# All gathered expert rows of a layer as two half rows an index, in place of the first 92

**Trace summary.** One profiled execution on the slowest core, in us unless ns is written; L12 is line 12 of the kernel. 1 busy time (PEld: TensorE's weight loads), 2 busy tenths in 40 slices (PEclk: granted clock), 3 DMA queues, 4 the chain that ended last, 5 costly groups with the idle time before them and its releaser, 6 DMA issues. The chain is left out here.

```text
span 3651.5 us, 63184 instructions
## 1 busy us (share of the span) xinstructions
PE 3544.0 (97%) x26568; PEld 3262.1 (89%) x26568; DVE 2423.2 (66%) x4155; ACT 425.8 (12%) x1016; POOL 1246.7 (34%) x956
## 2 busy tenths in 40 slices
PE   7999999999999999999979999999999999999998
PEld 6778885999999999999967788859999999999998
DVE  7986853894698555455479868538936985554554
ACT  1014311110111000000010143111101110000000
POOL 3520000033333365555336100001333333656764
PEclk9999999999999999999999999999999999999999
DMA  5341114599999999999744401146999999999996
GB/s 173 126 145 39 36 59 121 205 407 413 405 413 413 394 401 393 394 389 390 294 139 138 147 25 41 59 128 227 408 414 397 414 409 394 411 398 395 402 386 263
DMA packets 316856, 1023.04 MB, mean 280 GB/s; under 512 B 60407, under 2 KB 171383, under 8 KB 231607
## 3 DMA queue, kind: packets, MB, share of 16 engines
q0 software_dynamic: 123264, 616.47, 42.4%
q1 hardware_dynamic: 193312, 402.53, 30.1%
HBM read 1105.05 MB, written 2.10 MB: 303 GB/s over the span
## 5 line engine op out<-in xcount | busy, mean ns | idle before, releaser
L1961 PEld LDWEIGHTS bank<-ex_W,ex_tile 128*128 128x128 f32 x8192 | 1061.1, 190 | 33.9 <-DMA ex_tile<-in_peer_v,ex_wanted 26.5
L1961 PE MATMUL bank<-ex_W,ex_tile 128*128 128x152 f32 x8192 | 1075.0, 293 | 16.3 <-DMA ex_tile<-in_peer_v,ex_wanted 15.8
L1882 PE MATMUL bank<-ycT,ex_tile 128*128 128x152 f32 x8192 | 1075.7, 293 | 0.0
L1882 PEld LDWEIGHTS bank<-ycT,ex_tile 128*128 128x128 f32 x8192 | 1063.3, 190 | 0.6
L1821 POOL DMA_INDIRECT ex_row<-in_peer_u,ex_rows_half x256 | 269.5, 1053 | 1496.0 <-DVE ex_rows L2126 507.7
L2182 DVE CUSTOM_DVE_ANT_0 ex_row<-ex_row,ex_h_wide 128x2048 f32<-128x2048 f32 x208 | 476.4, 2293 | 346.7 <-DMA ex_row<-in_peer_u,ex_rows_half 173.1
L2190 DVE SCALAR_TENSOR_TENSOR ex_sums<-ex_row,ex_weight,ex_sums 128x2048 f32<-128x2048 f32 x140 | 329.2, 2352 | 277.1 <-DMA ex_row<-in_peer_v,ex_rows 193.9
L1832 POOL DMA_INDIRECT ex_tile<-in_peer_v,ex_wanted x256 | 420.9, 1644 | 218.1 <-PE bank L1961 160.5
L480 PE MATMUL pj_bank<-pj_hT,pj_piece 128*128 128x256 f32 x2048 | 455.2, 382 | 4.2 <-DVE pj_hT L833 4.2
L480 PEld LDWEIGHTS pj_bank<-pj_hT,pj_piece 128*128 128x128 f32 x2048 | 388.1, 191 | 70.2 <-issue 14.0
L2190 DVE SCALAR_TENSOR_TENSOR ex_h_wide<-ex_row,ex_weight,ex_h_wide 128x2048 f32<-128x2048 f32 x62 | 145.9, 2353 | 133.6 <-DMA ex_row<-in_peer_v,ex_rows 133.6
(11 more groups left out here) (412 smaller groups left out, 3414.9 us busy)
## 6 DMA issues: line engine op xcount, KB each, us to landing
ex_tile<-in_peer_uT SPq DMA_DIRECT2D x256, 1024.0 KB, 8.6
pj_piece<-in_w_in SPq DMA_DIRECT2D x32, 2048.0 KB, 8.9
arena<-in_w_out SPq DMA_DIRECT2D x20, 1024.0 KB, 5.1
query_w<-in_peer_w_query SPq DMA_DIRECT2D x16, 1024.0 KB, 6.3
rw_low_rank<-in_w_out SPq DMA_DIRECT2D x12, 512.0 KB, 3.5
ex_row<-in_peer_u,ex_rows_half POOLq DMA_INDIRECT x256, 11.3
ex_tile<-in_peer_v,ex_wanted POOLq DMA_INDIRECT x256, 10.0
rw_chunk<-in_w_out SPq DMA_DIRECT2D x6, 512.0 KB, 3.9
```

The lines of the kernel that those rows point to most:

```text
L1882: mm = mmul(o, ring[:, j % SLOTS, k * P:k * P + P], hT[k // 4][:, k % 4, 0:DENSE], start=(k == 0), stop=(k == KT - 1))
L1961: mm = mmul(bank[:, at_, lo:lo + DENSE], ring[:, i % SLOTS, m * P:m * P + P], W[:, j, :], start=(j == 0 and m % 3 == 0), stop=(j == TILES ...
```

**Starting point.**

| | before |
|---|---|
| median of 3 runs | 3666.21 us (3663.05 to 3668.19) |
| profiled execution, its own time | 3653.3 us |
| its span, granted clock | 3651.5 us, 0.995 |
| TensorE matmul / weight load busy | 3544.0 us (97%) / 3262.1 us (89%) |
| VectorE, GpSimd, ScalarE busy | 2423.2, 1246.7, 425.8 us |
| gather queue (q0): packets, MB, share of 16 engines | 123264, 616.47, 42.4% |
| DMA, mean over the span | 280 GB/s |

**Task.**

```python
def peer_ffn(h, w_query, sub_keys, expert_u, expert_v):
    ...
        idx = jnp.take_along_axis(cand_i, pos, axis=-1)
        gate = jax.nn.softmax(top_s, axis=-1)
        u = jnp.take(expert_u, idx, axis=0)
        act = jax.nn.gelu(jnp.einsum('chkd,cd->chk', u, xc, preferred_element_type=jnp.float32),
                          approximate=False)
        vsel = jnp.take(expert_v, idx, axis=0)
        return jnp.einsum('chk,chkd->cd', (gate * act).astype(xc.dtype), vsel)
```

**Modification.** Rows 92 to 207 of a layer are also fetched as two indirect DMAs of 4 KB an index, one for each half of the row, with indices 2r and 2r+1 into the table seen as half rows. The index arrays for it are made for all three sets of tokens (12 and 2 small VectorE instructions a layer, in place of 10 and 1); the array of whole-row indices goes, and the counts of the semaphores follow. The bytes, the order of the gathers, the ring and the arithmetic stay.

```diff
 def landed(n):
-    return sum(16 if i >= rows_ahead(0) else 32 for i in range(n % RING, n + 1, RING))
+    return sum(32 for i in range(n % RING, n + 1, RING))
...
-        rows_half = sb(st, "ex_rows_half", [P, 2, SIZES[0]], U32)
-        rows = sb(st, "ex_rows", [P, SPARSE], U32)
+        rows_half = sb(st, "ex_rows_half", [P, 2, SPARSE], U32)
...
                 def gather(n):
                     s, table, step = SERVES[n]
-                    if n == rows_ahead(0):
-                        pool.wait_ge(rows_ready, 4 + 2 + 4)
-                    if s == 2 and table == 0 and step == 0:
-                        pool.wait_ge(rows_ready, 4 + 2 + 4 + 1)
+                    if table == 0 and step == 0:
+                        pool.wait_ge(rows_ready, (4, 4 + 8, 4 + 8 + 2)[s])
                     if n >= RING:
                         pool.wait_ge(place_free, n - RING + 1)
-                    if n >= rows_ahead(0):
-                        nc.gpsimd.indirect_dma_start(
-                            out=place[:, n % RING, :], out_offset=None, in_=whole_rows[table][:, :],
-                            in_offset=bass.IndirectOffsetOnAxis(ap=rows[:, SET_AT[s] + step:SET_AT[s] + step + 1], axis=0))\
-                            .then_inc(row_in[n % RING], 16)
-                        return
                     for half in range(2):
                         nc.gpsimd.indirect_dma_start(
                             out=place[:, n % RING, half * D // 2:(half + 1) * D // 2], out_offset=None,
                             in_=tables[table][:, :],
-                            in_offset=bass.IndirectOffsetOnAxis(ap=rows_half[:, half, step:step + 1], axis=0))\
+                            in_offset=bass.IndirectOffsetOnAxis(ap=rows_half[:, half, SET_AT[s] + step:SET_AT[s] + step + 1],
+                                                                axis=0))\
                             .then_inc(row_in[n % RING], 16)
...
                     for s in range(2):
-                        for q in range(P // SIZES[s]):
-                            V.tensor_scalar(rows[lane(s, q), steps_of(s)], flat[own(s), SIZES[s] * q:SIZES[s] * q + SIZES[s]],
-                                            layer_base[own(s), :], None, ALU.add).then_inc(rows_ready, 1)
+                        for half, base in enumerate((layer_base, half_on)):
+                            for q in range(P // SIZES[s]):
+                                V.tensor_scalar(rows_half[lane(s, q), half, steps_of(s)],
+                                                flat[own(s), SIZES[s] * q:SIZES[s] * q + SIZES[s]], base[own(s), :],
+                                                2.0, ALU.add, ALU.mult).then_inc(rows_ready, 1)
...
-                    V.tensor_scalar(rows[:, steps_of(2)], found[:, 0], layer_base[:], None, ALU.add).then_inc(rows_ready, 1)
+                    for half, base in enumerate((layer_base, half_on)):
+                        V.tensor_scalar(rows_half[:, half, steps_of(2)], found[:, 0], base[:], 2.0, ALU.add, ALU.mult)\
+                            .then_inc(rows_ready, 1)
```

**Forecast.** The prediction took TensorE and the DMA engines, nearly balanced, to bound the second expert pass. Smaller packets (6 to 12 us) plus waiting for v tiles (7 us) added 13 to 19 us, giving 3681 us, range 3662 to 3715.

**Outcome.** The kernel now needs 4.7% more time.

The changed kernel took 3838.5 us (median of 4 runs, 3833.0 to 3841.7) against 3667.0 us for the kernel before (median of 4 runs, 3663.1 to 3668.2): ratio 1.047, 95% interval 1.0453 to 1.0486, 171.5 us slower. The forecast was 3681 us, with a range of 3662 to 3715.

The account below looks back on a forecast made before the run.

Parts of the forecast that it names:

- TensorE and DMA nearly balanced in the second pass: Second expert pass: TensorE needs 4.2 us a tile, the gather queue is 98.7% busy; at most 16 us idle to win.
- GpSimd's load of about 3.5 us a tile, under TensorE's 4.2: Second pass: 232 added issues at 0.96 us raise GpSimd from 2.6 to about 3.5 us a tile, still under TensorE.
- 3% of the added issue time turning into waiting, 7 us: Second pass: 3% of 222 us of added GpSimd issue time becomes waiting for v tiles, 7 us more.
- Smaller packets, 6 to 12 us at the end: Second-pass gathers: half rows move slower, 12 to 23 us for 232 rows, of which 6 to 12 us reaches the end.
- about half of the stretch waited on DMA: Second pass: about half waits on DMA, so of 12 to 23 us packet cost only 6 to 12 us counts.
- The other side, v tiles let through first and 3655 us: Second pass: slower-issued rows let v tiles through, TensorE's 16 us idle shrinks by two thirds, 3655 us; faster had chance 0.19.

**Why the prediction was wrong.**

The forecast was 3681 us, and 3838.5 us were measured. The main cause of the 171.5 us by which the change made the kernel slower: GpSimd became the engine that sets the pace of the second expert pass. Two things make it so together. Each row takes two issues in place of one (an issue is GpSimd's instruction that starts an indirect DMA), and an issue that starts while VectorE multiplies a row waits until that product is over. With the half rows kept but the product replaced by an equally long reduce of one input, the kernel took 3672.6 us; with whole rows and the same reduce, 3661.1 us; with whole rows and the full products but one small issue a row added, 3822.8 us; the change itself, 3838.5 us. So either of the two without the other costs little (half rows under the reduce 11.5 us, products with whole rows some 2 us), and both together make nearly all of the loss.

**TensorE and DMA nearly balanced in the second pass: right for the kernel before.** TensorE's 4.2 us for each tile of the v table stood against a gather queue that was busy 98.7% of the stretch. How near GpSimd was is the next step.

**GpSimd's load of about 3.5 us a tile, under TensorE's 4.2: this step failed.** The measured pace was 5.0 us a tile. Two things were missing. First, the 0.30 us between issues: 230 issues in 400 us make 69 us, 0.9 us a tile. They alone would have brought the forecast's 3.5 us to about 4.4, over TensorE's 4.2. Second, the mean durations were taken as fixed costs. The v tile's mean of 1.64 us was 0.99 us of work and 0.65 us of waiting for VectorE; with whole rows and one-input reduces in VectorE it fell to 1.01 us. That waiting isn't a constant, it grows as GpSimd loses its spare time. In 400 us (1300 to 1700 us) the kernel before made 93 + 87 issues, which took 230.6 us, where as free ones they would take 93 x 0.99 + 87 x 0.95 = 174.7 us: 55.9 us of waiting, 0.64 us a row. Its idle time was 170.3 us, of which 180 x 0.30 = 54 us were gaps and 116 us spare. The changed kernel made 80 + 150 issues in 331.6 us, where free ones take 80 x 1.00 + 150 x 0.94 = 221 us: 110.6 us of waiting, 1.47 us for each of 75 rows.

The spare time was often just the time of a product: 66.9 us of the idle time, in 32 waits, ended when VectorE had freed a place at the end of a product, and a GpSimd that waits for that has no issue under way to be held up. So in this stretch 87 more issues at 0.94 + 0.30 us, 108 us, would just have fitted into the 116 us by themselves. But once they fill it, every product catches an issue (113 of 113 products in the first layer, against 48 of 112 before), and 87 x (1.47 - 0.64) = 72 us come on top. 108 + 72 - 116 = 64 us over, 0.7 us for each of the 93 tiles: from 4.3 to 5.0 us a tile, which is what was measured. (The 1.47 us are the changed kernel's own, so this is a reckoning afterwards and no second test.)

The second layer had less room from the start: there 75 of 112 products of the kernel before already held up an issue. Reckoned in the same way (3130 to 3530 us), its waiting was 0.87 us a row and its spare time 90 us, so that 89 more issues, 110 us, would have been 20 us too many even at the same waiting; in the changed kernel (3230 to 3630 us) the waiting was 1.42 us a row.

The Trainium skill, page "SBUF — State Buffer", section "SBUF: two separate sides", says that VectorE and GpSimd share a pair of SBUF ports as an exclusive lock, which a VectorE operation with two SBUF inputs takes against a GpSimd operation that reads SBUF. By that rule, the trace agrees: issues inside two-input products end 0.81 to 0.88 us after them, and issues inside one-input reduces take 0.94 to 1.00 us as free ones do. The ports themselves stand in no trace; the runs show which operations hold an issue up, and for how long. The Trainium skill says on the same page, in "A bandwidth-pool intuition that's wrong (but worth ruling out)", of a DMA issued by GpSimd that overlaps a VectorE tensor_copy, that it is "blocked until DVE-end + ~115 ns"; here the end of the issue comes 0.81 to 0.88 us after the product, and for this kernel that measurement decides.

**3% of the added issue time turning into waiting, 7 us: the term that was mis-sized.** It had no row behind it. The two layers' second passes alone grew by 85.4 + 83.3 = 168.7 us in the profiled executions, some three quarters of the 222 us of added issue time.

**Smaller packets, 6 to 12 us at the end: not refuted in size.** With one-input reduces in both, half rows cost 3672.6 - 3661.1 = 11.5 us over whole rows. But the forecast halved its cost of packets because about half of the stretch waited on DMA, and no row shows that half: TensorE's matmuls of the pass stood idle for DMA only 15.8 us, beside 1075.0 us of work. The difference of 11.5 us also contains later issues, for which the forecast had put another 7 us, so the two weren't told apart. It is less than a tenth of the loss.

**The other side, v tiles let through first and 3655 us: did not happen.** Rows that are issued more slowly hold back the v tile behind them, since one engine issues both in order; TensorE's idle time before v tiles rose from 16.3 to 135.7 us.

The second passes hold 168.7 of the 184.4 us between the two profiled executions. Some 11 us of the rest lie in the first passes (573.8 and 575.9 us before, 580.0 and 580.9 us after), and were not followed further.

**What to carry to other kernels.**

When a change adds instructions to an in-order engine, write that engine's time per step as free durations, plus the gaps between them, plus waits, each from the trace by itself; a mean duration far above the shortest ones contains a wait (here 1.64 us against 0.98), and that wait grows when the spare time goes. Here the median would have told it in one layer alone: 0.99 us in the first, 1.59 us in the second. Look for the operation of another engine that ends a fixed time before the end of each long instruction. Splitting a gather costs issues on GpSimd whatever the bytes: here the third issue a tile took the DMA queue from 98.7% to 92.3% busy and left TensorE waiting.

**What the runs showed of the hardware.**

An indirect DMA costs GpSimd 0.94 us for 128 indices of 4 KB, 0.95 us for 128 of 8 KB, 0.99 to 1.01 us for the v tiles (128 of 8 KB, with a bounds check on the index), and 0.85 us for 16 indices of 32 bytes, each with 0.30 us to the next: the size hardly matters. An issue that is held up ends its free duration less some 0.12 us after the product: 0.81 us after it for a half row, 0.87 us for a v tile, 0.72 us for the 16 small indices.

A product of VectorE with two SBUF inputs holds an issue up only if the issue begins a moment after the product: in the three traces with full products (the kernel before, the changed one, and whole rows with a small extra issue; first layer's second pass) all lengthened issues began 0.05 us or more after their product, and those that began inside a product and were not lengthened did so in its first 0.09 us. A second row as input is not the only thing that holds an issue up: so did the pass's products of a row with one number a partition (TENSOR_SCALAR, 1.29 to 1.48 us), and the eight issues that began inside one in the kernels before and after ended 0.80 to 0.87 us after it. Nor does every operation that writes a wide result: a TENSOR_TENSOR of 64x512 with one input in SBUF and one in PSUM takes 0.70 us, and the six issues that began in its first 0.42 us (one in the kernel before, five in the two kernels with reduces) took their free 0.93 to 0.95 us.

The products pay nothing: with an issue already under way at their start they took 2.33 us in the mean, and without one 2.33 us (85 and 28 products of the changed kernel, first layer's second pass). The Trainium skill, page "SBUF — State Buffer", section "SBUF: two separate sides", says that whichever of the two starts first gets the ports for the whole instruction and the other blocks; for an indirect DMA's issue that starts first, these durations do not show it.
